# Two transformer blocks on one core: token sums by adding DMAs, and x scaled in pieces

**Profiler page.** One profiled execution on the slowest core, in us unless ns is written; L12 is line 12 of the kernel. 1 busy time (PEld: TensorE's weight loads), 2 busy tenths in 40 slices (PEclk: granted clock), 3 DMA queues, 4 the chain that ended last, 5 costly groups with the idle time before them and its releaser, 6 DMA issues.

```text
span 2777.6 us, 40863 instructions
## 1 busy us (share of the span) xinstructions
PE 2677.4 (96%) x17248; PEld 2334.5 (84%) x17248; DVE 1849.7 (67%) x2208; ACT 1094.3 (39%) x1401; POOL 302.0 (11%) x287
## 2 busy tenths in 40 slices
PE   9999999999999999999769999999999999999975
PEld 8778777877888887888659999999999999999975
DVE  6556567853546565428987777878687777878654
ACT  5344345524312434223334443444344443443424
POOL 1003100620000000112420000000000000000015
PEclk9999999999999999999889999999999999999987
DMA  6325321442222211423124555565555555565551
GB/s 223 99 71 223 100 76 65 168 152 91 97 91 102 81 63 55 159 92 137 61 81 133 137 137 137 122 144 143 136 125 130 143 137 137 122 143 138 130 212 61
DMA packets 249829, 337.11 MB, mean 121 GB/s; under 512 B 8992, under 2 KB 218016, under 8 KB 231088
## 3 DMA queue, kind: packets, MB, share of 16 engines
q1 hardware_dynamic: 231712, 260.23, 28.8%
q0 software_dynamic: 17648, 74.00, 12.3%
q10 hardware_dynamic: 288, 0.27, 0.0%
HBM read 272.60 MB, written 58.72 MB: 119 GB/s over the span
## 4 chain that ended last, share of the span: by engine, by line
PE 83%; DVE 9%; DMA 3%; ACT 2%; issue 2%; POOL 1%; DVEq 0%; ACTq 0%; POOLq 0%
PE ps L948 10%; PE ps L950 9%; PE ps L949 9%; PE ps L1654 8%; PE ps L1656 8%; PE ps L1655 8%; PE ps L1702 5%; PE ps L1701 5%; PE ps L1703 5%; DVE raw L3449 2%; DVE w_lo L3434 2%; DMA raw<-weights 1%; PE ps L1557 1%; PE ps L1556 1%; PE ps L1555 1%
## 5 line engine op out<-in xcount | busy, mean ns | idle before, releaser
L2379 ACT ACTIVATE w_hi<-raw 128x1024 fp32r<-128x1024 f32 x360 | 380.1, 1059 | 697.8 <-DVE raw L3449 277.1
L3434 DVE TENSOR_TENSOR w_lo<-raw,w_hi 128x1024 fp32r<-128x1024 f32 x360 | 441.7, 1233 | 276.2 <-ACT w_hi L2379 274.5
L948 PE MATMUL ps<-h_hi,w_hi 128*128 128x512 f32 x1200 | 481.5, 401 | 0.0
L950 PE MATMUL ps<-h_hi,w_lo 128*128 128x512 f32 x1200 | 468.1, 390 | 0.0
L949 PE MATMUL ps<-h_lo,w_hi 128*128 128x512 f32 x1200 | 467.8, 390 | 0.0
L1654 PE MATMUL ps<-h_hi,w_hi 128*128 128x256 f32 x1280 | 363.5, 284 | 16.5 <-DVE w_lo L3434 16.5
L2505 DVE TENSOR_TENSOR w_lo<-raw,w_hi 128x2048 fp32r<-128x2048 f32 x103 | 245.9, 2388 | 198.2 <-ACT w_hi L1816 198.1
L1655 PE MATMUL ps<-h_lo,w_hi 128*128 128x256 f32 x1280 | 363.4, 284 | 0.0
L1656 PE MATMUL ps<-h_hi,w_lo 128*128 128x256 f32 x1280 | 363.4, 284 | 0.0
L1816 ACT ACTIVATE w_hi<-raw 128x2048 fp32r<-128x2048 f32 x103 | 196.7, 1910 | 353.2 <-PE ps L950 310.3
L1654 PE MATMUL ps<-s_hi,w_hi 128*128 128x256 f32 x960 | 273.5, 285 | 16.3 <-DVE w_lo L3434 8.9
(11 more groups left out here) (500 smaller groups left out, 4556.5 us busy)
## 6 DMA issues: line engine op xcount, KB each, us to landing
raw<-weights SPq DMA_DIRECT2D x241, 512.0 KB, 5.0
raw<-weights SPq DMA_DIRECT2D x111, 1024.0 KB, 4.8
y_sum<-y_part POOLq DMA_DIRECT2D x80, 512.0 KB, 5.4
x_spill<-X POOLq DMA_DIRECT2D x8, 1024.0 KB, 8.9
x_res<-x_in SPq DMA_DIRECT2D x4, 1024.0 KB, 7.1
x<-X POOLq DMA_DIRECT2D x4, 1024.0 KB, 4.5
x_res<-x SPq DMA_DIRECT2D x4, 1024.0 KB, 6.9
X<-x_spill POOLq DMA_DIRECT2D x4, 1024.0 KB, 10.0
```

Source lines behind the costliest of these rows:

```text
L948: pe.matmul(o, w_hi[:, s % 2, w], h_hi[:, t, :], start=(t == 0), stop=False)
L950: mm = pe.matmul(o, w_lo[:, s % 2, w], h_hi[:, t, :], start=False, stop=(t == 15))
L2379: A(hi_form(f), raw_block(p), ACT.Copy).then_inc(w_hi_ready, 1)
L3434: V.tensor_tensor(lo_form(f), raw_block(p), hi_form(f).bitcast(F32), ALU.subtract).then_inc(w_ready, 1)
```

**Old kernel.**

| | before |
|---|---|
| median of three runs | 2779.51 us |
| the profiled execution's own time | 2779.43 us |
| its span in the trace | 2777.6 us |
| TensorE (PE) busy | 2677.4 us, 96% |
| VectorE (DVE) busy | 1849.7 us, 67% |
| ScalarE (ACT) busy | 1094.3 us, 39% |
| GpSimd (POOL) busy | 302.0 us, 11% |
| mean granted TensorE clock | 0.982 of full speed |

**Computes.**

```python
def conv_ffn(h, up, conv_w, conv_b, down):
    hid = causal_dwconv(h @ up.astype(h.dtype), conv_w, conv_b)
    gate, val = jnp.split(hid, 2, axis=-1)
    return (jax.nn.gelu(gate) * val) @ down.astype(h.dtype)
...
        x = x + rms_norm(y, post_mix_norm[l])
        h = rms_norm(x, pre_ffn_norm[l])
        y = conv_ffn(h, ffn_up[l], ffn_conv_w[l], ffn_conv_b[l], ffn_down[l])
        x = x + rms_norm(y, post_ffn_norm[l])
```

**Change tried.** The quarters of X are scaled in place by ScalarE, the T2 halves with the negative gain, and four steps of adding DMAs (each in two parts of 512 KB) turn the quarters into the four sums, which then lie in X; ScalarE and VectorE split them there. The signs of two weight combinations and of one sum are changed to fit. The x of the residual is taken in eight pieces of two tiles, one in each of the segments 1 to 8: loaded into a free y_part buffer, scaled by VectorE, stored again. At the end x is only loaded. The last four weight units are loaded in another order, into other buffers, and their rounding and remainders stand at other places of the ScalarE and VectorE programs.

```diff
-            pool.wait_ge(h_ready, 84)
-            order.link(combine(s3_f[:, :, :], h_hi[:, K1, T1], h_hi[:, K1, T2], ALU.subtract))
-            order.link(combine_more(s3_f[:, :, :], h_lo[:, K1, T1], ALU.add))
-            combine_more(s3_f[:, :, :], h_lo[:, K1, T2], ALU.subtract).then_inc(sem("s_made"), 1)
...
+            q11, q21, q12, q22 = (0, T1), (0, T2), (8, T1), (8, T2)
+            for step, (out, a) in enumerate(((q22, q21), (q21, q11), (q11, q22), (q12, q11))):
+                for c in range(2):
+                    if step == 0:
+                        pool.wait_ge(*again("gained", c + 2))
+                    else:
+                        pool.wait_ge(*again(f"sums_{c}", 16 * step))
+                    pool.dma_start(X[:, out[0] + 4 * c:out[0] + 4 * c + 4, out[1]],
+                                   X[:, a[0] + 4 * c:a[0] + 4 * c + 4, a[1]], accum_op=ALU.add).then_inc(sums[c], 16)
...
+            def take_x(s):
+                t = 2 * (s - X_SEGS[0])
+                pool.wait_ge(*again("y_stored_0", 16 * (stored_before(8 * s + 4) + 1)))
+                pool.dma_start(y_part[:, 0:2, :], x_spill2[:, t:t + 2, :]).then_inc(sem("x_part"), 16)
+                pool.wait_ge(sem("x_scaled"), s - X_SEGS[0] + 1)
+                pool.dma_start(x_spill2[:, t:t + 2, :], y_part[:, 0:2, :]).then_inc(y_stored[0], 16)
...
-            pool.wait_ge(rstd_ready, 5)
-            pool.wait_ge(sem("x_back"), 128)
-            for t in range(16):
-                nc.gpsimd.tensor_tensor(x_back(t)[:, 0, :], x_back(t)[:, 0, :], rstd[:, :], ALU.mult).then_inc(sem("x_scaled"), 1)
             add_squares(6, range(14), E1)
...
+            def gain(c):
+                for t in range(4 * c, 4 * c + 4):
+                    for k in (t, t + 8):
+                        A(X[:, k, T1], X[:, k, T1], ACT.Identity, scale=par("pre_ffn", k))
+                        ins = A(X[:, k, T2], X[:, k, T2], ACT.Identity, scale=minus_gain[:, k:k + 1])
+                ins.then_inc(sem("gained"), 1)
...
+            gain(0)
             act.wait_ge(sem("mean_ready"), 1)
             A(root[:, :], root[:, :], ACT.Sqrt, scale=1.0 / D).then_inc(root_ready, 1)
             step_hi(U_FFN, U_FFN // 2, 5)
+            gain(1)
             gelu(0)
...
+                if x == N_FORMS - 2:
+                    step_hi_end(0)
+            step_hi_end(1)
+            round_values(2 * (SEGS - 2) + 3)
+            take_y(HALVES - 1)
...
+            def scale_x_part(k):
+                dve.wait_ge(*again("x_part", 16 * (k + 1)))
+                V.tensor_tensor(y_part[:, 0:2, :], y_part[:, 0:2, :], bm(rstd[:, :], 2), ALU.mult).then_inc(sem("x_scaled"), 1)
```

More of the change, by code:

```diff
@@ L116, in half_place @@
     places = pair_places(g)
+    if n // 8 == SEGS - 2 and k >= 6:
+        return places[i]
     return (places[0], places[3], places[1], places[2])[i]
@@ L136, with stored_before @@
 NTH_LOAD = loads_into_places()
+X_SEGS = range(1, 9)
+def stored_before(n):
+    return n // 2 + (0 if n % 2 else sum(8 * s + 4 < n for s in X_SEGS))
 PARAM_SIZES = [("g0", 16), ("g1", 16), ("final", 16), ("pre_mix", 16), ("post_mix", 16), ("pre_ffn", 16),
@@ L268, in two_blocks_kernel @@
                           raw_in_3=("x_landed_3", 48), y_stored_0=("rope_c_landed", 64), y_stored_1=("attn_c_landed", 112),
-                          y_back_0=("mix_c_landed", 272), y_back_1=("rotated_0", 256), y_back_2=("rotated_1", 256),
+                          y_back_0=("mix_c_landed", 336), y_back_1=("rotated_0", 320), y_back_2=("rotated_1", 384),
+                          sums_0=("mix_c_landed", 272), sums_1=("rotated_0", 256), x_part=("rotated_1", 256),
                           y_back_3=("x_spilled", 192), combined=("sc_done", 48), act_took=("k_taken", 4),
-                          dve_took=("l_o", 6), s_made=("gates", 6), f_conved=("sc_read", 48))
+                          dve_took=("l_o", 6), gained=("gates", 6), y_added=("pt_read", 36), f_conved=("sc_read", 48))
         def sem(name):
@@ L417, in two_blocks_kernel @@
         f_lo = wf.take("f_lo", [128, 4, S], F32R)
[L418 to L430, removed]
+        R_AT = wf.at
+        s1_hi = wf.take("s1_hi", [128, 8, 256], F32R)
+        s2_hi = wf.take("s2_hi", [128, 8, 256], F32R)
+        f_hi_end = nc.alloc_sbuf_tensor_at("f_hi_end", [128, 4, S], F32R, offset=R_AT)
+        f_lo_end = nc.alloc_sbuf_tensor_at("f_lo_end", [128, 4, S], F32R, offset=R_AT + 16 * S)
+        token_sums = nc.alloc_sbuf_tensor_at("token_sums", [128, KT, S], F32R, offset=X0)
         T1, T2 = slice(0, 256), slice(256, 512)
         K1, K2 = slice(0, 8), slice(8, 16)
+        s1_lo, s2_lo, s3_hi, s3_lo = token_sums[:, K2, T2], token_sums[:, K1, T1], token_sums[:, K2, T1], token_sums[:, K1, T2]
+        s1_f, s2_f, s3_f, s4_f = X[:, K2, T2], X[:, K1, T1], X[:, K1, T2], X[:, K2, T1]
         hid = wf.take("hid", [128, 2, 2 + S])
@@ L436, in two_blocks_kernel @@
         y_part = wf.take("y_part", [128, 4, S])
-        hid_b = nc.alloc_sbuf_tensor_at("hid_b", [128, 2, 2 + S], F32, offset=wf.at - 16 * S)
+        minus_gain = wf.take("minus_gain", [128, KT])
+        hid_b = nc.alloc_sbuf_tensor_at("hid_b", [128, 2, 2 + S], F32, offset=wf.at - 16 * S - 64)
         mixed = nc.alloc_sbuf_tensor_at("mixed", [128, 4, 256], F32, offset=SQUARES_AT)
@@ L442, in two_blocks_kernel @@
         w_lo_ahead = nc.alloc_sbuf_tensor_at("w_lo_ahead", [128, UNIT], F32R, offset=W0 + 16 * S * 4 + 4 * UNIT)
[L443 to L446, removed]
+        x_back_1 = nc.alloc_sbuf_tensor_at("x_back_1", [128, 8, S], F32, offset=H0 + 2 * KT * S)
+        x_back_2 = nc.alloc_sbuf_tensor_at("x_back_2", [128, 8, S], F32, offset=H0 + 6 * KT * S)
+        w_hi_end = nc.alloc_sbuf_tensor_at("w_hi_end", [128, 2, UNIT], F32R, offset=H0)
+        w_lo_end = nc.alloc_sbuf_tensor_at("w_lo_end", [128, 2, UNIT], F32R, offset=H0 + 4 * KT * S)
         H1, H2 = slice(0, S // 2), slice(S // 2, S)
@@ L472, in lo_form, with end_unit @@
             return w_lo[:, half, cols]
+        def end_unit(n):
+            if n in (0, 3):
+                return w_hi[:, n // 3, :], w_lo[:, n // 3, :]
+            return w_hi_end[:, n - 1, :], w_lo_end[:, n - 1, :]
         def up_bank(g, i):
@@ L599, in two_blocks_kernel @@
         combined = sem("combined")
+        sums = [sem(f"sums_{c}") for c in range(2)]
         x_landed = [sem(f"x_landed_{k}") for k in range(4)]
@@ L697, in load_halves @@
                         sp.wait_ge(*again("combined", 4 * (g + 1)))
+                    elif g == PAIRS - 1:
+                        sp.wait_ge(w_ready, ready(f + 5))
                     else:
@@ L716, in _ @@
                     load_halves(8 * s + 6, 2, 4 * s + 3)
[L717 to L722, removed]
+            for n in range(4):
+                sp.wait_ge(w_ready, ready((N_FORMS - 3, N_FORMS - 1, N_FORMS, N_FORMS + 1)[n]))
+                sp.dma_start(raw[:, 1 - n % 2, :], weights[N_UNITS - 4 + n]).then_inc(raw_landed[1 - n % 2], 16)
             for k in range(8):
@@ L854, in _ @@
-            combine_more(s4_f[:, K1, T2], s2_lo[:, :, :], ALU.subtract).then_inc(sem("s_made"), 1)
-            for n in range(HALVES):
+            q11, q21, q12, q22 = (0, T1), (0, T2), (8, T1), (8, T2)
[7 more added lines that the diff above has]
+                                   X[:, a[0] + 4 * c:a[0] + 4 * c + 4, a[1]], accum_op=ALU.add).then_inc(sums[c], 16)
@@ L857, in _, with store_y @@
+            def store_y(n):
                 q, e = n % 8 // 2, n % 2
@@ L860, in _, with load_y @@
                                accum_op=ALU.add if n >= 8 else ALU.bypass).then_inc(y_stored[e], 16)
+            def take_x(s):
[4 more added lines that the diff above has]
+                pool.dma_start(x_spill2[:, t:t + 2, :], y_part[:, 0:2, :]).then_inc(y_stored[0], 16)
+            for n in range(HALVES - 2):
+                store_y(n)
+                if n % 8 == 5 and n // 8 in X_SEGS:
+                    take_x(n // 8)
             last = pair_form(PAIRS - 1)
-            pool.wait_ge(w_used, used(last + 2))
-            for k in range(4):
+            def load_y(k):
                 for e in range(2):
-                    pool.wait_ge(*again(f"y_stored_{e}", 16 * (4 * (SEGS - 2) + k + 1)))
+                    pool.wait_ge(*again(f"y_stored_{e}", 16 * (stored_before(HALVES - 8 + 2 * k + e) + 1)))
                 pool.dma_start(y_acc[:, 4 * k:4 * k + 4, :], y_sum[:, 4 * k:4 * k + 4, :]).then_inc(sem(f"y_back_{k}"), 16)
-            pool.wait_ge(w_used, used(last + 6))
+            pool.wait_ge(w_used, used(last + 5))
+            for k in range(3):
+                load_y(k)
+            store_y(HALVES - 2)
+            store_y(HALVES - 1)
+            load_y(3)
             for k in range(4):
                 pool.dma_start(x_back(4 * k, 4), x_spill2[:, 4 * k:4 * k + 4, :]).then_inc(sem("x_back"), 16)
-            pool.wait_ge(rstd_ready, 5)
-            pool.wait_ge(sem("x_back"), 128)
-            for t in range(16):
```

(141 more changed lines are left out.)

**Predicted.** TensorE, busy 96% of the span, was taken as the limit, so only its gaps could be won: 2779.5 us less 35 at the end and 25 in the opening gave about 2719 us, range 2698 to 2746.

**After the run.** Faster: a run takes 2.6% less time than it did.

The changed kernel takes 2706.86 us (median of four runs, 2703.6 to 2711.05) where the kernel before takes 2779.74 us beside it: a ratio of 0.9737, 95% interval 0.972 to 0.9754. The profiled execution of the changed kernel is the fastest of its four (2703.6 us, span 2701.7 us), so the two traces lie 75.9 us apart and the medians 72.9 us.

A forecast was written before the change was run, and what follows sets the result against it.

The forecast's parts named there:

- The end: Last down-projection: the 31.2 us gap behind GpSimd's load and scaling of x closes; about 35 us with the shorter gap.
- The short gap ahead of it: Before the 31.2 us gap: the 6.4 us gap, making the last values and first unit, shrinks; counted in the 35 us.
- VectorE held up by GpSimd: Opening of the feed-forward part: GpSimd's sums slow VectorE (remainder 6.47 against 2.20 us); most of a 20.3 us wait goes.
- The size of the opening: Opening of the feed-forward part: 25 us won of 45.7 us of gaps, as sums and their splits still come late.
- the 7 us assumed: Opening: each of four adding DMAs in series takes perhaps 7 us, the chain some 28 us behind the scaling's second half.
- No cost in the segments: Segments: VectorE has one more operation in each of eight, TensorE stays the limit; nothing counted.

**Why the prediction was right.**

The forecast was 2719 us with a range of 2698 to 2746, made of 35 us won at the end and 25 us in the opening; the kernel came to 2706.9 us, 72.9 us less than before. The main cause of the gain: GpSimd operations were taken away from two places where they held up others, and the two places weigh about the same by the traces. In the opening, where GpSimd's sums had slowed VectorE's own operations, 38.4 us were won; at the end, where the squares had stood behind the load and the scaling of x on GpSimd, 37.5 us.

- *The end, forecast about 35 us: right.* The forecast said that loading and scaling x on GpSimd ahead of the squares held TensorE for 31.2 us. In the kernel before, GpSimd waited 24.0 us for the load and then scaled for 19.6 us. With x loaded and scaled there again in place of the pieces, and nothing else put back, TensorE's longest wait there grew from 3.8 to 36.4 us and the span from 2701.7 to 2733.9 us. Of the 37.5 us won behind the last store of a sum of down-projections, the waits make 34.2 us (39.3 to 5.1). The rest goes with the clock (behind that store TensorE was busy for 62.8 us before and for 58.2 us now): behind the old gap of 31.2 us, in which it stood still, TensorE ran at a granted clock of 0.50 of full speed from 2731 to 2735 us, the lower of its two levels (1.2 GHz), and was back at 1.00 from 2737 us.
- *The short gap ahead of it, forecast to shrink: nearly nothing in it.* With the rounding and remainders of the last weight units back at their old places the kernel took 2706.3 us, as much as with the new ones: one wait of 6.4 us had become two, of 1.3 and 3.8 us. That the 35 us came out so close is in part luck: they counted on this gap too, and not on the clock.
- *VectorE held up by GpSimd, forecast as the cause in the opening: right, and now shown.* With three GpSimd operations put back that nobody reads, five adds of squares took 16.4 us instead of 3.8, TensorE again waited 11.4 us, and the kernel took 2717.0 us. With six small ones at the first seven products it took 2715.6 us. These are two of the three places where sums were made; the first store of a down-projection sum came 12.5 and 10.4 us later with them, 22.9 of the 38.4 us if the two add up. That the third place, five operations from 1335 to 1361 us, worked in the same way rests on the trace of the kernel before, where VectorE's operations beside them were 12.9 us longer than now; among them a remainder took 6.47 us and not 2.29.
- *The size of the opening, forecast 25 us of 45.7: too small, and this is the term that missed.* It was 38.4 us. The forecast took off 20 us because the sums would come late. The adding DMAs did take 7.4 us in the middle, near the 7 us assumed, but they cost only 3.7 us: with them left out, the first store of a down-projection sum came no earlier than that. ScalarE could begin to scale at 1324 us, as it too no longer waited for VectorE's adds of squares, so the chain started early; with the three GpSimd operations put back beside those adds it started 12.9 us later. The forecast also left out the clock. The waits fell by 33.6 us and the stretch by 38.4 us; from 1290 us to the first store the same 516 matmuls kept TensorE busy for 109.8 us before, at a mean granted clock of 0.84, and for 105.0 us now, at 0.94.
- *No cost in the segments, where VectorE now scales x in eight pieces: right.* From the first to the last of those stores the traces take 1225.6 us before and 1225.7 us now, though VectorE has eight operations more.

**What to carry to other kernels.**

That GpSimd is idle 89% of the time does not make work on it free: look at what VectorE's operations of the same shape take beside it and apart from it, and if VectorE is on the chain, give such sums to DMAs or ScalarE or put them where VectorE has slack. Look also at how the clock recovers behind a gap before counting what its closing is worth: here the two places gave 3.3 and 4.8 us more than the waits that went. Work that only prepares data for the end can be done in pieces in a stretch where TensorE is the limit, if the end is a chain through one slow engine.

**What the runs showed of the hardware.**

In these traces VectorE and GpSimd exclude each other by whole operations, and do not share in part: an add of 128x512 that takes 0.69 us alone took 5.63 us where a GpSimd operation of 4.62 us started 0.46 us behind its start, and it ended 0.55 us after that one. It goes the other way too, as the kernel before shows: VectorE's remainder of 6.47 us, from 1345.25 to 1351.72 us, ends 2.15 us after one GpSimd operation (it takes 2.29 us alone), and the next GpSimd operation, below, is 6.49 us long where one of the same shape took 4.62 us. Not every operation of VectorE is open to it (timeline of the kernel before, VectorE and GpSimd):

```profile
1351.64 3.34 DVE L3527 RECIPROCAL rstd<-rstd 128x512 f32<-128x512 f32 x1
1354.90 0.62 DVE L3529 SCALAR_TENSOR_TENSOR root<-hid_b,ps 128x512 f32<-128x512 f32 x1
...
1349.65 6.49 POOL L846 TENSOR_TENSOR s_f<-s_f,h_hi 128x2048 f32<-128x2048 f32 x1
```

The reciprocal has one input in SBUF (the memory that the engines work from), the other operation one in SBUF and one in PSUM (where TensorE's products arrive); both ran beside the GpSimd operation as fast as in the changed kernel (3.34 and 0.63 us). The Trainium skill, "SBUF — State Buffer", section "SBUF: two separate sides", says that VectorE and GpSimd share a pair of ports that one of them holds as a lock for its whole instruction: GpSimd, or a VectorE operation that has two SBUF inputs (against a GpSimd operation that reads SBUF) or is in a two-port mode. These rows agree with that. The page also gives the pair to whichever starts first; by these records the add started 0.46 us ahead of the GpSimd operation and still waited for it, and no run here settles that.

An adding DMA within SBUF of 512 KB landed in 5.5 to 11.1 us, 7.4 in the middle, against 5.4 us in the middle for the stores of y_sum of the same size.
